# Rotary position step and rope squares of a latent attention: from VectorE to matmuls on TensorE

**Profiler page.** How to read it: one execution, slowest core, us unless ns; L and a number is a source line. 1 busy time by engine, 2 the same in 40 slices (tenths; PEclk the granted TensorE clock), 3 DMA queues, 4 the chain that set the end, 5 groups by cost and what they waited for, 6 DMA issues and landing times.

```text
span 2854.3 us, 58651 instructions
## 1 busy us (share of the span) xinstructions
PE 2794.6 (98%) x22948; PEld 2759.3 (97%) x22948; DVE 1661.0 (58%) x2140; ACT 1251.6 (44%) x1531; POOL 114.9 (4%) x133
## 2 busy tenths in 40 slices
PE   8899999999999999999999999999999999999998
PEld 7788999999999999999999999999999999999998
DVE  6556777666666544554555665555655555555444
ACT  5346554443434343443444554444444443344343
POOL 0002210000000000000002300000000000000000
PEclk9999999999999999999999999999999999999999
DMA  6543455555555555555554445555555555555545
GB/s 222 122 140 112 123 150 177 184 176 189 181 181 193 185 185 181 179 182 183 180 173 166 159 163 191 179 176 176 185 184 192 184 184 184 183 176 195 185 167 177
DMA packets 141053, 499.97 MB, mean 175 GB/s; under 512 B 17325, under 2 KB 19757, under 8 KB 140944
## 3 DMA queue, kind: packets, MB, share of 16 engines
q1 hardware_dynamic: 136832, 491.34, 50.6%
q0 software_dynamic: 4112, 7.02, 1.7%
HBM read 494.04 MB, written 4.19 MB: 175 GB/s over the span
## 4 chain that ended last, share of the span: by engine, by line
PE 91%; DVE 3%; ACT 2%; DMA 2%; issue 1%; DVEq 1%; ACTq 0%; SPq 0%
PE acc L1207 29%; PE acc L1209 29%; PE acc L1208 29%; DMA raw<-in_wts 1%; DVE wlo L742 1%; ACT whi L422 1%; PE aux L1249 1%; PE aux L1240 0%; PE aux L1312 0%; PE aux L1310 0%; DMA h<-in_hT 0%; PE aux L1424 0%; PE aux L1304 0%; PE aux L1318 0%; PE aux L1324 0%
## 5 line engine op out<-in xcount | busy, mean ns | idle before, releaser
L742 DVE TENSOR_TENSOR wlo<-raw,whi 128x1024 fp32r<-128x1024 f32 x926 | 1121.7, 1230 | 850.0 <-ACT whi L422 845.6
L1207 PE MATMUL acc<-xh,whi 128*128 128x256 f32 (+2 forms) x4976 | 1419.7, 285 | 27.2 <-DVE wlo L742 16.5
L1209 PE MATMUL acc<-xh,wlo 128*128 128x256 f32 (+2 forms) x4976 | 1405.4, 282 | 0.0
L1208 PE MATMUL acc<-xl,whi 128*128 128x256 f32 (+2 forms) x4976 | 1402.8, 282 | 0.0
L422 ACT ACTIVATE whi<-raw 128x1024 fp32r<-128x1024 f32 x926 | 954.4, 1054 | 870.2 <-PE acc L1209 800.3
L1207 PEld LDWEIGHTS acc<-xh,whi 128*128 128x128 f32 x4976 | 942.2, 189 | 35.0 <-issue 16.5
L1208 PEld LDWEIGHTS acc<-xl,whi 128*128 128x128 f32 x4976 | 939.1, 189 | 0.7
L1209 PEld LDWEIGHTS acc<-xh,wlo 128*128 128x128 f32 x4976 | 939.6, 189 | 0.0
L1207 PE MATMUL acc<-acth,whi 128*128 128x256 f32 x1408 | 397.2, 282 | 4.8 <-issue 4.5
L1208 PE MATMUL acc<-actl,whi 128*128 128x256 f32 x1408 | 396.6, 282 | 0.0
L1209 PE MATMUL acc<-acth,wlo 128*128 128x256 f32 x1408 | 396.5, 282 | 0.0
(11 more groups left out here) (277 smaller groups left out, 2356.4 us busy)
## 6 DMA issues: line engine op xcount, KB each, us to landing
raw<-in_wts SPq DMA_DIRECT2D x928, 512.0 KB, 4.2
h<-in_hT SPq DMA_DIRECT2D x4, 544.0 KB, 5.0
distances<-quads POOLq DMA_DIRECT2D x1, 2048.0 KB, 46.7
bias<-distances POOLq DMA_DIRECT2D x16, 128.0 KB, 2.4
out_T<-h SPq DMA_DIRECT2D x4, 512.0 KB, 3.5
bias<-in_rp POOLq DMA_DIRECT2D x16, 64.0 KB, 4.8
bias<-in_rp POOLq DMA_DIRECT2D x8, 44.0 KB, 4.8
bias<-in_rp POOLq DMA_DIRECT2D x8, 42.0 KB, 4.6
```

Source lines behind the costliest of these rows:

```text
L742: dve.tensor_tensor(wlo[:, slot_of(at, j), :], raw[:, slot_of(at, j), :], whi[:, slot_of(at, j), :].bitcast(F32), ALU.subtract).then_inc(l ...
L1207: pe.matmul(dst, hi, x_hi(kt), start=kt == 0, stop=False)
L1208: pe.matmul(dst, hi, x_lo(kt), start=False, stop=False)
L1209: last = pe.matmul(dst, lo, x_hi(kt), start=False, stop=kt == chunks * per_chunk - 1)
```

**Timings so far.**

- time, median of 3: 2856.06 us
- the profiled execution's own time: 2855.93 us
- its span: 2854.3 us
- TensorE busy (matmuls): 2794.6 us, 98%
- VectorE busy: 1661.0 us, 58%
- ScalarE busy: 1251.6 us, 44%
- mean granted TensorE clock: 0.996
- the eight MLA heads: about 99 to 326 us of the span

**Reference program.**

```python
def apply_rope(x, cos, sin):
    half = x.shape[-1] // 2
    x1, x2 = x[..., :half], x[..., half:]
    return jnp.concatenate([x1 * cos - x2 * sin, x2 * cos + x1 * sin], axis=-1)

def mla_attention(cq, ckv, k_pe, cq_g, ckv_g, w_q_up, w_kv_up, q_g, k_g, cos, sin):
    ...
    k_nope, v = kv[..., :MLA_NOPE_DIM], kv[..., MLA_NOPE_DIM:]          # 128, 128 per head
    k = jnp.concatenate([k_nope, jnp.broadcast_to(k_pe[:, :, None, :], (B, L, MLA_HEADS, MLA_ROPE_DIM))], axis=-1)
    q = rmsnorm(q, q_g)                                                 # over 128 + 64 features
    k = rmsnorm(k, k_g)
    q = jnp.concatenate([q[..., :MLA_NOPE_DIM], apply_rope(q[..., MLA_NOPE_DIM:], cos, sin)], axis=-1)
    k = jnp.concatenate([k[..., :MLA_NOPE_DIM], apply_rope(k[..., MLA_NOPE_DIM:], cos, sin)], axis=-1)
    ...
    # softmax(q k^T * scale) v per head
```

**Modification.** A 64 x 64 matrix `rot` with entries 1 and -1 is loaded with the constants. A matmul with it swaps and negates the halves of the rope features into bank 2 of `aux`, from which VectorE multiplies with the sine (whose table no longer carries the sign). The rope squares are no longer added to `sq2` by VectorE: two more matmuls of the ones with 64 rows accumulate them into the same banks. The last addition of the rotation stands in `mla_normed`. The steps `sqn` and `sqa` of the semaphores go, `rot` comes.

```diff
+        rot_s = sb("rot_s", [ROPE, ROPE])
...
-            for dst, src in ((ones_s[:], ones), (ident_s[:], ident), (tab[:, 0:2, :], cos_sin)):
+            for dst, src in ((ones_s[:], ones), (ident_s[:], ident), (tab[:, 0:2, :], cos_sin), (rot_s[:], rot)):
...
# ScalarE, mla_squares
-                act.activation(sq2[:, 1, :], flat(knope[:, bass.ds(hd, 1), :]), ACT.Square).then_inc(MLA.s["sqn"], 1)
+                act.activation(sq2[:, 1, :], flat(knope[:, bass.ds(hd, 1), :]), ACT.Square)
...
# VectorE
-            def rotated(dst, src):
-
-                dve.drain()
-                dve.tensor_tensor(dst[0:ROPE // 2], src[ROPE // 2:ROPE], sin_s[ROPE // 2:ROPE], ALU.mult)
-                dve.tensor_tensor(dst[ROPE // 2:ROPE], src[0:ROPE // 2], sin_s[0:ROPE // 2], ALU.mult)
-                dve.drain()
-                dve.tensor_tensor(src, src, cos_s, ALU.mult)
-                dve.drain()
-                dve.tensor_tensor(dst, dst, src, ALU.add)
-
-            def add_key_rope_squares(hd):
-
-                dve.wait_ge(MLA.s["sqn"], hd + 1)
-                dve.tensor_tensor(sq2[0:ROPE, 1, :], sq2[0:ROPE, 1, :], kpe_sq, ALU.add)
-
-            def add_query_rope_squares(hd):
-                dve.wait_ge(MLA.s["sq"], hd + 1)
-                dve.tensor_tensor(sq2[0:ROPE, 0, :], sq2[0:ROPE, 0, :], sqr[:], ALU.add).then_inc(MLA.s["sqa"], 1)
+            def mla_rotate(hd):
+
+                dve.wait_ge(MLA.s["sums"], hd + 1)
+                dve.tensor_tensor(sqr[:], aux[0:ROPE, 2, 0:L], sin_s, ALU.mult).then_inc(MLA.s["rot"], 1)
+                dve.tensor_tensor(qg[:], qg[:], cos_s, ALU.mult)
 
             def mla_normed(hd):
                 dve.wait_ge(MLA.s["rs"], hd + 1)
                 dve.scalar_tensor_tensor(qn[:, 0:NQ], flat(qnope[:, bass.ds(hd, 1), Q0:L]),
                                          vec[:, VEC["q_nope_g"]:VEC["q_nope_g"] + 1], sq2[:, 0, Q0:L],
                                          ALU.mult, ALU.mult)
+                dve.drain()
+                dve.tensor_tensor(sqr[:], sqr[:], qg[:], ALU.add)
...
-            dve.wait_ge(consts_landed, NCONST)
-            rotated(kpe, kpe_g)
+            dve.wait_ge(kpe_rot, 1)
+            dve.tensor_tensor(kpe, aux[0:ROPE, 2, 0:L], sin_s, ALU.mult)
+            dve.tensor_tensor(kpe_g, kpe_g, cos_s, ALU.mult)
+            dve.drain()
+            dve.tensor_tensor(kpe, kpe, kpe_g, ALU.add)
...
                 if step == 0:
-                    add_key_rope_squares(hd)
                     if hd:
                         outputs(MLA, hd - 1, mixbh, mixbl, VEC["out_g"] + HEADS)
-                    add_query_rope_squares(hd)
                     low_part(AT_QKV, j)
...
                 elif step == 1:
-                    rotated(sqr[:], qg[:])
+                    mla_rotate(hd)
...
# TensorE
+            pe.matmul(aux[0:ROPE, 2, 0:L], rot_s[:], kpe_g, start=True, stop=True).then_inc(kpe_rot, 1)
...
             def mla_sums(hd):
-                pe.wait_ge(MLA.s["sqa"], hd + 1)
+                pe.wait_ge(MLA.s["sq"], hd + 1)
                 pe.wait_ge(MLA.s["done"], hd + 1)
                 for k in range(2):
-                    pe.matmul(aux[:, k, 0:L], ones_s[:], sq2[:, k, :], start=True, stop=True)
-                transpose_values(vc, MLA.kt).then_inc(MLA.s["sums"], 1)
+                    pe.matmul(aux[:, k, 0:L], ones_s[:], sq2[:, k, :], start=True, stop=False)
+                transpose_values(vc, MLA.kt)
+                for k in range(2):
+                    pe.matmul(aux[:, k, 0:L], ones_s[0:ROPE, :], sqr[:] if k == 0 else kpe_sq, start=False, stop=True)
+                pe.matmul(aux[0:ROPE, 2, 0:L], rot_s[:], qg[:], start=True, stop=True).then_inc(MLA.s["sums"], 1)
...
                 elif step == 1 and na >= 0:
 
                     pe.wait_ge(MLA.s["rs"], hd + 1)
+                    pe.wait_ge(MLA.s["rot"], hd + 1)
                     na_scores(na)
```

More of the change, by code:

```diff
@@ L101, in loads_of_slot, with build @@
     return at.i * (at.chunks // RING) + ((at.first.n + j) // RING + 1)
-def build(nc, hT, wts, vecs, ident, ones, tril, triu, cos_sin, rp, meta_b, na_mask, relT, onehot,
+def build(nc, hT, wts, vecs, ident, ones, tril, triu, rot, cos_sin, rp, meta_b, na_mask, relT, onehot,
           neg, inv_count, out):
@@ L235, in build @@
         lat_hi, lat_ready, lat_sum, lat_rs = sem("lat_hi"), sem("lat_ready"), sem("lat_sum"), sem("lat_rs")
+        kpe_rot = sem("kpe_rot")
         silu_in, silu_out = sem("silu_in"), sem("silu_out")
@@ L248, in build @@
         hg_ready, out_ready, stored = sem("hg_ready"), sem("out_ready"), sem("stored")
-        STEPS = ("sqn", "sq", "sqa", "vc", "sums", "rs", "qk", "vtp", "vt", "scores", "sx", "exp", "p", "pt", "ptc", "ptd", "pv", "out", "done")
+        STEPS = ("sq", "vc", "sums", "rot", "rs", "qk", "vtp", "vt", "scores", "sx", "exp", "p", "pt", "ptc", "ptd", "pv", "out", "done")
         S = {k: {s: sem(f"{k}_{s}") for s in STEPS} for k in ("na", "mla", "moba")}
@@ L291, in build @@
         assert AT_END.n + RING == NCH
-        NCONST = 3 * 16
+        NCONST = 4 * 16
         NA_DMAS = 7
@@ L1601, in _constants @@
     half = ROPE // 2
-    sign = np.where(np.arange(ROPE) < half, 1, -1)[:, None]
+    rot = np.zeros((ROPE, ROPE), f4)
+    rot[np.arange(half) + half, np.arange(half)] = -1
+    rot[np.arange(half), np.arange(half) + half] = 1
     inv = (f4(10000.0) ** (-np.arange(0, ROPE, 2, dtype=f4) / f4(ROPE))).astype(f4)
@@ L1623, in _constants @@
     return dict(ident=np.eye(P, dtype=f4), ones=np.ones((P, P), f4), tril=(i[:, None] > i[None]).astype(f4),
-                triu=(i[:, None] < i[None]).astype(f4), cos_sin=np.stack([np.cos(ang), np.sin(ang) * sign], axis=1).astype(f4),
+                triu=(i[:, None] < i[None]).astype(f4), rot=rot, cos_sin=np.stack([np.cos(ang), np.sin(ang)], axis=1).astype(f4),
                 na_mask=mask.reshape(QT, QR, L).transpose(1, 0, 2), onehot=onehot, neg=neg,
                 inv_count=np.broadcast_to(f4(1) / count, (P, len(WINDOWS), META)))
-_ARGS = ("hT", "wts", "vecs", "ident", "ones", "tril", "triu", "cos_sin", "rp", "meta_b", "na_mask", "relT",
+_ARGS = ("hT", "wts", "vecs", "ident", "ones", "tril", "triu", "rot", "cos_sin", "rp", "meta_b", "na_mask", "relT",
          "onehot", "neg", "inv_count")
```

**After the run.** The kernel now needs 0.56% more time.

The changed kernel takes 2873.27 us (2869.83 to 2874.22), the kernel before beside it 2855.99 us: the ratio is 1.0056, with a 95% interval of 1.0044 to 1.0068. It is 17.3 us slower by the medians. The execution that was profiled took 2870.79 us and has a span of 2869.1 us, 14.8 us more than before.

The account below looks back on a forecast made before the run. TensorE was taken to bound the kernel where the change acts, except in a hole awaiting weights. 6 x 1.45 + 0.5 = 9.2 us, plus 0.5 us for the late addition, gave 9.7 us more: 2865.8 us, range 2862.0 to 2870.0 us.

Parts of the forecast that it names:

- VectorE isn't on the path: Heads: VectorE loses six operations and gets three, about 0.43 us each; gives nothing back except where TensorE waits for it.
- the heads that pay: Six heads after the first two, where TensorE's extra matmuls were to cost 1.45 us each.
- the late addition: Rotation's last addition, behind the inverse norm: delays normed queries by about 0.5 us; most heads have slack, 0.5 us in all.
- The first two heads are free: First two heads: the extra 2.9 us of TensorE work falls into the hole where weights are awaited anyway.
- The strongest way to the other side: TensorE loses fewer waits, the hole swallows a third head's work: under 5 us left, about 2860.5 us; no separate chance.
- Three matmuls cost 1.45 us per head: Each head on TensorE: three added fp32 matmuls of 272 columns, 0.46 to 0.52 us each, 1.45 us together.
- The shared key costs 0.5 us: Before the heads: the change's extra TensorE work for the shared key costs 0.5 us.
- the opposite risk: The hole hides nothing and the later query costs 0.5 us in six heads: 2871 us; no separate chance.

**Why the prediction was wrong: the terms of the sum.**

The forecast was 2865.8 us with a range of 2862 to 2870 us; the kernel took 2873.27 us. That TensorE bounds this part, that the change makes the kernel slower, and where it does, came out as said. That VectorE isn't on the path did not hold in the heads that pay (see the late addition). The main cause of the slowdown is the work added to TensorE where it has no idle time: with the three matmuls but without the late addition the score matmuls of the last head start 11.2 us later than before, and that kernel is slower by 0.27% (2866.1 against 2857.42 us). The rest is the late addition and what came with it. Step by step:

**The first two heads are free: right.** I had said that a wait for weights swallows their extra work. With the new code in these two heads only, the scores of the first head lag by 2.73 us and those of the second by 0.71 us, and the time isn't clearly different (ratio 1.0006 [0.9996, 1.0015]). The strongest way to the other side, that the wait swallows a third head's work too, did not come: with the addition moved back ahead of the norm, the step from the second to the third head is 26.41 us against 24.50 us before.

**Three matmuls cost 1.45 us per head: too low.** With the addition moved back ahead of the norm, they cost 26.40 - 24.53 = 1.87 us from the third to the fourth head, and 1.68 to 1.72 us in the heads with neighbourhood work; 176.17 - 165.59 = 10.6 us over six heads, where I had 8.7. I had taken 0.46 us each from two matmuls that follow each other with the same form of weights, and 0.52 us from three with 64 rows. Here the form changes three times, from 128 rows to 64, to a 64x64 matrix, and back to the chunk, and at each change the weight load isn't hidden: the loads' timeline shows the array's loader idle for 0.18, 0.36 and 0.41 us ahead of them, and the matmuls 0.56 us apart. With the weights padded to 128 rows the first of these gaps went, worth 0.18 us a head. Not every change of form opens one: the transposes, with 128x91, follow 128x128 weights without a gap. What sets the gap stays open. But the kernel before had shown the price already: ahead of its score matmuls with 64 rows, and ahead of the chunk behind them, the loader idles for 0.39 us, in every head.

The loads themselves aren't longer or shorter, as the lines of the source line with the ones show (ns: least, median, most), before and after:

```profile
L1304 PEld LDWEIGHTS aux<-sq,ones_s x16: 188/190/191, 169.8 to 249.1; 128*128 128x128 f32 x16
```

```profile
L1300 PEld LDWEIGHTS aux<-sqr,ones_s x8: 182/184/186, 172.1 to 257.6; 64*128 64x128 f32 x8
```

The Trainium skill, "TensorE: Matmul & The Clock Gate", section "LDWEIGHTS (loading the stationary operand)", says that a load's time follows the columns and not the rows; the 184 ns of 64 rows against 190 ns of 128 agree.

**The shared key costs 0.5 us: nothing of it is seen.** From the matmuls of the latent's sums to that of the distances, with the key's rotation between them, it took 97.77 - 83.67 = 14.10 us before and 98.58 - 84.49 = 14.09 us after. A wait of 0.7 us for VectorE's eviction that TensorE had there before is gone.

**The late addition costs 0.5 us in all: this step failed.** I had said that most heads have slack between VectorE's last normed operand and the scores, and had even read that the first head has none. The third head has none to spare either: before, VectorE was done there at 176.68 + 0.42 = 177.10 us and TensorE started its scores at 177.19 us. Such a near tie isn't in the list of waits, and the chain of waits shows TensorE alone.

```profile
176.68 0.42 DVE L866 TENSOR_TENSOR qr<-sqr,sq 64x258 f32<-64x258 f32 x1
177.19 1.57 PE L1310 MATMUL aux<-kn,qn 128*86 128x272 f32 x6
```

In the last four heads, those with neighbourhood work, TensorE had even less: each time its scores started 0.05 to 0.06 us after VectorE's last operation ahead of them, the reduction of the neighbourhood scores (in the last head 317.23 + 1.00 = 318.23 us against 318.28 us). So VectorE set the start of the scores there. With the addition moved back ahead of the norm, where VectorE waits for ScalarE anyway, the steps to the third and fourth head shortened by 0.3 us and those of the later heads by 0.5 to 0.6 us: 2.8 us in six heads. In the later heads the addition delays not only these scores but the scaled scores of the neighbourhood attention behind them in VectorE's program, and TensorE's wait for those went from 1.7 to 3.3 us. I had named as the opposite risk that the first two heads pay too and that the addition costs 0.5 us in six heads, for 2871 us: its second half came true, its first did not.

**The clock wasn't in the sum at all.** Behind the longest of those waits, 1.84 and 1.86 us in two profiled executions of the changed kernel, TensorE fell to its lower level, 1.2 GHz, about 0.5 us after its scores had started (from 270 to 272 us the granted clock is 0.50 in both). Over 28 us the granted clock was 0.94 in one and 0.82 in the other, and 1.00 in the kernel before and with the addition moved back. Against the latter the step from the sixth to the seventh head was longer by 2.15 and by 5.21 us; less the 0.5 us that the addition cost in the neighbouring steps, 1.6 and 4.7 us are left for the clock. The clock's own numbers come near: 28 x (1 - 0.94) = 1.7 us and 28 x (1 - 0.82) = 5.0 us. The Trainium skill, the same page, section "HAM oscillation — how this bites in real kernels", tells that matmuls behind a wait can start at the low clock and pay for it each time; here they started at the full clock and lost it just behind the start. The kernel with the rotation alone has as long a wait there, 1.8 us, and its clock stayed up, so the wait alone doesn't settle it; what else is needed stays open.

Together, for the second profiled execution, up to the last head's scores: 0.2 us from the start and the first heads, 10.6 us of matmuls, 2.8 us of late addition and 4.7 us of low clock make 18.3 us, and 18.33 us is what the trace has. For the first one it is 0.8 + 10.6 + 2.8 + 1.6 = 15.8 us. These sums close because the clock's term is what the others leave; what supports it by itself is the 1.7 and 5.0 us from the granted clock. By the end of the spans 17.8 and 14.8 us are left.

What VectorE was relieved of brought nothing beyond the 0.7 us at the shared key: its busy time fell by 1661.0 - 1651.9 = 9.1 us, but it waits where the rotation stood. In the third head it now waits 2.31 us for TensorE's rotation and 2.07 us for ScalarE's rounded part, where it had waited 1.47 us for that part.

**What to carry to other kernels.**

Before work is moved from an idle engine to the one that sets the time, price it by the matmuls with their neighbours: where weights of 64 rows or 64 columns met others here, a load could stand open on either side, for 0.18 to 0.41 us. And look at how far apart two engines are at a meeting point even where no wait is listed; an operation of 0.43 us behind a late semaphore cost 0.3 to 0.6 us in each of six heads here; ahead of that semaphore the same operation falls into a time in which VectorE waits for ScalarE anyway. Work put where the engine waits for weights anyway cost nothing that is clear of the noise here, so the same change can be free in two heads and dear in six.

**What was not expected of the hardware.**

A padded matrix of 128 rows hides its load behind a preceding 128-row transpose, where the 64-row one leaves 0.18 us; but the 128x64 rotation matrix had 0.36 us of idle loader ahead of it and 0.41 us behind, just as the 64x64 one. A wait of 1.9 us was followed by a stretch at the low clock whose length differed between two executions of one kernel, which cost 1.6 us in one and 4.7 us in the other.
